# First mixer's attention: scaled probabilities, stationary values in two column tiles, branches summed in PSUM, compression by column tiles

**Profiler page.** One profiled execution on the slowest core, in us unless ns is written; L12 is line 12 of the kernel. 1 busy time (PEld: TensorE's weight loads), 2 busy tenths in 40 slices (PEclk: granted clock), 3 DMA queues, 4 the chain that ended last, 5 costly groups with the idle time before them and its releaser, 6 DMA issues.

```text
span 3159.8 us, 34800 instructions
## 1 busy us (share of the span) xinstructions
PE 3013.9 (95%) x15222; PEld 1846.6 (58%) x15222; DVE 845.0 (27%) x1717; ACT 402.2 (13%) x1031; POOL 177.9 (6%) x247
## 2 busy tenths in 40 slices
PE   7789999889999999999997999989999999989998
PEld 5667777564333333333333777576777777576776
DVE  5735554742000000000001332152332101152002
ACT  4420002431000000000000000130000000131000
POOL 6300002500000000000000000000000000000000
PEclk9789999889999999999998999999999999999999
DMA  5228984404999999999996763513763444513442
GB/s 188 94 90 290 328 291 158 148 1 166 369 392 351 377 392 353 377 393 352 375 395 249 253 226 125 194 54 133 253 227 127 165 147 132 187 54 133 136 150 93
DMA packets 266290, 704.59 MB, mean 223 GB/s; under 512 B 9286, under 2 KB 132439, under 8 KB 241556
## 3 DMA queue, kind: packets, MB, share of 16 engines
q1 hardware_dynamic: 225072, 622.38, 53.8%
q10 hardware_dynamic: 38036, 75.61, 6.8%
q0 software_dynamic: 3024, 4.31, 0.5%
HBM read 698.06 MB, written 1.05 MB: 221 GB/s over the span
## 4 chain that ended last, share of the span: by engine, by line
PE 88%; DVE 7%; DMA 2%; ACT 2%; issue 1%; DVEq 0%; POOL 0%; SPq 0%; ACTq 0%
PE PS L1786 86%; DVE M L1252 1%; DMA ring<-in_moe_w_up_dram 1%; DMA ring<-in_w_in_dram 1%; PE PS L2164 1%; PE PS L1998 1%; DVE SM L1385 0%; DVE SM L1669 0%; DVE PS L1383 0%; PE PS L1812 0%; ACT R L990 0%; ACT R L671 0%; DVE PS L1666 0%; PE PS L2372 0%; DVE SM L1073 0%
## 5 line engine op out<-in xcount | busy, mean ns | idle before, releaser
L1786 PE MATMUL PS<-XT,ring 128*128 128x256 f32 x4480 | 1005.5, 384 | 11.5 <-ACT GS L970 7.9
L1786 PEld LDWEIGHTS PS<-XT,ring 128*128 128x128 f32 x4480 | 860.4, 193 | 176.7 <-issue 55.8
L1786 PE MATMUL PS<-ring,R 128*32 128x256 f32 (+2 forms) x3616 | 718.6, 489 | 0.6 <-ACT R L879 0.6
L1786 PEld LDWEIGHTS PS<-ring,R 128*32 128x32 f32 (+2 forms) x3616 | 291.7, 137 | 366.8 <-issue 330.5
L1786 PE MATMUL PS<-ring,GS 128*64 128x512 f32 (+3 forms) x2048 | 301.3, 543 | 1.1 <-ACT XT L899 0.8
L1786 PE MATMUL PS<-ring,KZ 128*64 128x512 f32 (+3 forms) x2048 | 301.5, 543 | 0.1
L1137 DVE TENSOR_TENSOR QT<-QT,PS 128x256 f32<-128x256 f32 x116 | 48.9, 421 | 828.3 <-ACT QT L730 828.3
L1786 PEld LDWEIGHTS PS<-ring,GS 128*64 128x64 f32 (+1 forms) x2048 | 100.0, 123 | 196.8 <-issue 191.7
L1786 PEld LDWEIGHTS PS<-ring,KZ 128*64 128x64 f32 (+1 forms) x2048 | 99.8, 123 | 196.0 <-issue 191.5
L1786 PE MATMUL PS<-ring,XT 128*128 128x512 f32 (+2 forms) x512 | 199.5, 552 | 1.2 <-ACT XT L694 1.2
L730 ACT ACTIVATE QT<-PS 128x256 f32<-128x256 f32 x116 | 44.5, 384 | 1093.1 <-PE PS L1786 1093.1
(11 more groups left out here) (323 smaller groups left out, 1866.8 us busy)
## 6 DMA issues: line engine op xcount, KB each, us to landing
ring<-in_moe_w_gate_dram SPq DMA_DIRECT2D x32, 2048.0 KB, 11.0
ring<-in_moe_w_up_dram SPq DMA_DIRECT2D x32, 2048.0 KB, 10.8
ring<-in_moe_w_down_dram SPq DMA_DIRECT2D x32, 2048.0 KB, 10.8
ring<-in_moe_w_gate_dram SPq DMA_DIRECT2D x32, 1536.0 KB, 11.2
ring<-in_moe_w_up_dram SPq DMA_DIRECT2D x32, 1536.0 KB, 6.9
ring<-in_moe_w_down_dram SPq DMA_DIRECT2D x32, 1536.0 KB, 8.9
ring<-in_ffn_wg_dram SPq DMA_DIRECT2D x44, 1024.0 KB, 5.4
ring<-in_ffn_wu_dram SPq DMA_DIRECT2D x44, 1024.0 KB, 8.0
```

The costliest lines, as they stand in the source:

```text
L1786: return e.matmul(o, lhsT, rhs, start=first, stop=last)
```

**Old kernel.**

| | us |
|---|---|
| median of 3 runs | 3164.19 (3156.39 to 3166.11) |
| the profiled execution's own time | 3161.57 |
| its span | 3159.8 |
| TensorE matmul busy | 3013.9 (95%) |
| VectorE busy | 845.0 (27%) |
| ScalarE busy | 402.2 (13%) |
| GpSimd busy | 177.9 (6%) |
| share of the chain that ended last | TensorE 88%, VectorE 7%, DMA 2%, ScalarE 2% |

**Task.**

```python
q, k_c, v_c, k_s, v_s, k_w, v_w, g_logit, u = jnp.split(h @ w_in[layer], split_points, axis=-1)
q = rope_partial(rms_norm(q, q_norm_g[layer]), positions)
k_cmp = compress_blocks(k_c, cmp_pos_k[layer], cmp_w1_k[layer], cmp_w2_k[layer])
k_cmp = rope_partial(rms_norm(k_cmp, k_norm_g[layer, 0]), pos_cmp)
v_cmp = compress_blocks(v_c, cmp_pos_v[layer], cmp_w1_v[layer], cmp_w2_v[layer])
...
gates = jax.nn.sigmoid(g_logit).reshape(b, s, N_HEADS, N_BRANCH)
attn_out = nsa_attention(q, k_cmp, v_cmp, k_slc, v_s, k_win, v_w, gates)
conv_out = conformer_conv(u, conv_w[layer], conv_b[layer], conv_ln_g[layer], conv_ln_b[layer])
x = x + jnp.concatenate([attn_out, conv_out], axis=-1) @ w_out[layer]
```

**Change tried.** The factor 1/8 of the scores moves into the gain of the queries. The probabilities are multiplied by gate over sum before they are transposed. The values become the stationary operand, 64 columns at a time, in the upper or lower half of the columns of TensorE; all three branches add up in one PSUM bank per half of tokens, with channels on the partitions, from which the output's operand is copied. The compression takes the windows as stationary operand, in four column tiles of 32, copies the result out and adds the four parts up by a product with a folding matrix. The swapped keys come from products with other output partitions instead of VectorE copies. The order changes too: of the projections, of the windows' copies (ahead of the first head norm), of the groups (second half of tokens first, compressed last), of the layer norm's steps, and of the output's products of the convolution's channels.

```diff
-CB = LN[:, 0:960].rearrange("p (q m n) -> p q m n", q=2, m=16)
+CB = LN[:, 0:1024].rearrange("p (q m n) -> p q m n", q=2, m=16)
+HIDS = LN[:, 3328:3584]
+PROJ = ((0, 1), (1, 1), (0, 0), (0, 2), (1, 0), (1, 2))
-GROUPS1 = [(b, kind, v) for kind in (1, 0, 2) for b in range(2) for v in range(2)]
+GROUPS1 = [(1, kind, v) for kind in (1, 2) for v in range(2)] + [(0, kind, v) for kind in (1, 2) for v in range(2)]
+GROUPS1 += [(b, 0, v) for b in range(2) for v in range(2)]
...
 # GpSimd
+e.tensor_scalar(G12[:, 0:8, :], bc(QKG[:, l, 0, :], [P, 8, 64], (1,)), 0.125, None, MUL).then_inc(s_pool.sem, 1)
...
 # ScalarE
+e.wait_ge(*s_hp(st, 1))
+e.activation(HIDS, PS[:, 2, 0:256], ACT.Copy).then_inc(s_hids.sem, 1)
+taps(4)
 for b in range(2):
     e.wait_ge(*s_qT(st, b + 1))
     e.activation(QT[:, 0:4, b * P:b * P + P], PS[:, 4 + b, :].rearrange("p (c n) -> p c n", c=4),
                  ACT.Copy).then_inc(s_q.sem, 1)
-taps(8)
...
 for i in range(12):
     exps(i)
     if i >= 2:
         copies(i - 2)
...
 for b in range(2):
-    e.wait_ge(*s_oT(st, b + 1))
-    e.activation(MT[:, 0:4, b * P:b * P + P], PS[:, 4 + b, :].rearrange("p (c n) -> p c n", c=4),
+    e.wait_ge(*s_pv(st, 10 + 2 * b))
+    e.activation(MT[:, 0:4, b * P:b * P + P], PS[:, 6 + b, :].rearrange("p (c n) -> p c n", c=4),
                  ACT.Copy).then_inc(s_oTc.sem, 1)
...
 # VectorE
-e.tensor_reduce(mx, s4[:, :, 0:nk], AX, MAX, negate=True).then_inc(*v.up())
-e.wait_ge(*v.last())
-e.tensor_scalar(mx, mx, 0.125, None, MUL).then_inc(s_mx.sem, 1)
+e.tensor_reduce(mx, s4[:, :, 0:nk], AX, MAX, negate=True).then_inc(s_mx.sem, 1)
...
+def scaled(i):
...
+    e.wait_ge(*s_ex(st, i + 1))
+    e.reciprocal(cf, cf).then_inc(*v.up())
...
+        e.tensor_tensor(cf, cf, gv, MUL).then_inc(*v.up())
+    p4 = PB[:, i % 2, :].rearrange("p (j n) -> p j n", j=4)[:, :, 0:nk]
+    e.wait_ge(*v.last())
+    e.tensor_tensor(p4, p4, bc(cf, [P, 4, nk], (2,)), MUL).then_inc(s_pn.sem, 1)
...
 for i in range(12):
     soft(i)
-    if i >= 2:
-        copies(i - 2)
-    if i >= 3:
-        evacuate(i - 3)
+    if i >= 1:
+        scaled(i - 1)
...
 # TensorE
-        w = mm(PS[:, 3, 32 * q:32 * q + 30], w1[:, m, :], CB[:, q, m, :], m == 0, m == 15)
+        j = m % 4
+        w = mm(PS[32 * j:32 * j + 32, 2, q * P:q * P + P], CB[:, q, m, :], w1[:, m, :], m < 4, m >= 12)
+w.then_inc(s_hp.sem, 1)
+e.wait_ge(*s_hids(st, 1))
+for q in range(2):
+    w = mm(PS[:, 3, 32 * q:32 * q + 32], HIDS[:, q * P:q * P + P], C[:, CE:CE + 32], True, True)
 w.then_inc(s_hid.sem, 1)
...
-e.wait_ge(*s_q(st, 2))
-e.wait_ge(*s_cadd(st, 76))
-e.wait_ge(*s_own(st, 2))
-for ch in range(4):
-    w = mm(PS[:, 5, 0:256], ones, Y[:, ch, :], ch == 0, ch == 3)
-w.then_inc(s_lnm.sem, 1)
...
 def values(i):
...
-    for j in range(4):
-        h = 4 * u + j
-        for kc in range(nkc):
-            w = mm(PS[:, B, h * 64:h * 64 + 64], PTB[0:kp, i % 2, kc * 512 + j * P:kc * 512 + j * P + P],
-                   vv, kc == 0, kc == nkc - 1)
+    for kc in range(nkc):
+        e.wait_ge(*s_pta(st, PT1[i] + kc + 1))
...
+        for r in range(2):
+            w = mm(PS[64 * r:64 * r + 64, 6 + b, 256 * u:256 * u + 256], vv,
+                   PTB[0:kp, i % 2, kc * 512 + 256 * r:kc * 512 + 256 * r + 256],
+                   kind == 1 and kc == u == 0, kind == 0 and u == 1)
     w.then_inc(s_pv.sem, 1)
...
 for i in range(12):
     scores(i)
     if i >= 2:
         turn_p(i - 2)
     if i == 2:
+        e.wait_ge(*s_cadd(st, 76))
+        e.wait_ge(*s_own(st, 2))
+        e.wait_ge(*s_k(st, 8))
+        for ch in range(4):
+            w = mm(PS[:, 6, 0:256], ones, Y[:, ch, :], ch == 0, ch == 3)
+        w.then_inc(s_lnm.sem, 1)
+    if i >= 3:
+        values(i - 3)
...
+    if i == 9:
+        e.wait_ge(*s_conv(st, 1))
...
+    if i in (9, 10):
+        out(1, i - 9, range(4, 8))
+    if i == 11:
+        e.wait_ge(*s_ex(st, 11))
+        out(0, 0, range(4, 6))
 turn_p(10)
 values(9)
-e.wait_ge(*s_conv(st, 1))
-e.wait_ge(*s_ex(st, 11))
-out(0, range(4, 8))
+out(0, 0, range(6, 8))
 turn_p(11)
 values(10)
 e.wait_ge(*s_ex(st, 12))
-out(1, range(4, 8))
+out(0, 1, range(4, 8))
 values(11)
-e.wait_ge(*s_pta(st, 10))
-for b in range(2):
-    e.wait_ge(*s_oa(st, 3 + b))
-    for c in range(4):
-        w = e.transpose(PS[:, 4 + b, c * P:c * P + P], OA[:, b, c * P:c * P + P], ident)
-    w.then_inc(s_oT.sem, 1)
```

More of the change, by code:

```diff
@@ L30 @@
 CE = CR + 384
-NCONST = CE + 8
+NCONST = CE + 32
 CAP = 96
@@ L317, in build @@
         s_gel = signal("s_gel", mix1=1)
+        s_hp = signal("s_hp", mix1=1)
+        s_hids = signal("s_hids", mix1=1)
         s_kc = signal("s_kc", mix1=1)
@@ L334, in build @@
         s_pT = signal("s_pT", mix1=16, mix2=16)
-        s_ptv = signal("s_ptv", mix1=6, mix2=8)
-        s_pta = signal("s_pta", mix1=10, mix2=8)
+        s_ptv = signal("s_ptv", mix2=8)
+        s_pta = signal("s_pta", mix1=16, mix2=8)
+        s_pn = signal("s_pn", mix1=12)
         s_pv = signal("s_pv", mix1=12, mix2=8)
-        s_o = signal("s_o", mix1=6, mix2=8)
-        s_oa = signal("s_oa", mix1=4)
+        s_o = signal("s_o", mix2=8)
         s_own = signal("s_own", mix1=2)
@@ L422, in plan_mix1 @@
                 rg.plan(("up", st, f), s_up(st, 4))
-            for n, f in enumerate((1, 0, 2)):
-                rg.plan(("win", st, f), s_pj(st, n + 4))
-            rg.plan(("cmp", st), s_hid(st, 1), parts=2)
+            for f, n in ((1, 2), (0, 5), (2, 6)):
+                rg.plan(("win", st, f), s_pj(st, n))
+            rg.plan(("cmp", st), s_hp(st, 1), parts=2)
             for h in range(2):
@@ L469, in build, with score_bank @@
         PT1 = np.cumsum([0] + NKC1).tolist()
-        PA1 = np.cumsum([0] + [(i >= 6) + (n == 2) for i, n in enumerate(NKC1)]).tolist()
+        def score_bank(i):
+            if i < 4:
+                return PS[:, 2 * (i % 2):2 * (i % 2) + 2, :].rearrange("p k (j n) -> p (k j) n", j=2)
+            return PS[:, i % 2, :].rearrange("p (j n) -> p j n", j=4)
         block = ctx.enter_context(nc.Block())
@@ L601, in mix1 @@
                 e.memset(HP[:, :, 0:30], 0.0).then_inc(s_pool.sem, 1)
-                e.memset(KZC, 0.0).then_inc(s_pool.sem, 1)
+                e.memset(KZC, 0.0)
+                e.memset(CB[:, :, :, 30:32], 0.0).then_inc(s_pool.sem, 1)
                 e.memset(KZ[:, :], 0.0).then_inc(s_pool.sem, 1)
                 e.wait_ge(s_small, N_SMALL)
-                for lo, n, gi in ((0, 8, 0), (8, 2, 2), (10, 2, 3)):
+                e.tensor_scalar(G12[:, 0:8, :], bc(QKG[:, l, 0, :], [P, 8, 64], (1,)), 0.125, None, MUL).then_inc(s_pool.sem, 1)
+                for lo, n, gi in ((8, 2, 2), (10, 2, 3)):
                     e.tensor_copy(G12[:, lo:lo + n, :], bc(QKG[:, l, gi, :], [P, n, 64], (1,))).then_inc(s_pool.sem, 1)
@@ L785, in mix1 @@
                     e.activation(CACT[:, 1, :], CACT[:, 0, :], ACT.Sigmoid).then_inc(s_csig, 1)
-                for b in range(2):
-                    projected(b, 1)
-                    taps(8)
[L789 to L793, removed]
+                for n in range(6):
+                    projected(n)
+                    if n % 2:
+                        if n > 1:
+                            squared(n // 2 - 1)
+                        taps((8, 4, 0)[n // 2])
+                    else:
                         taps(8)
                 e.activation(GT, PRB[:, :, 1280:1304], ACT.Sigmoid).then_inc(s_gt.sem, 1)
-                taps(8)
+                e.wait_ge(*s_hp(st, 1))
+                e.activation(HIDS, PS[:, 2, 0:256], ACT.Copy).then_inc(s_hids.sem, 1)
+                taps(4)
                 for b in range(2):
@@ L810, in mix1 @@
                     e.activation(KZ1[64:128, k, 0, 1, :], PS[64:128, B, 256:512], ACT.Copy).then_inc(s_k.sem, 1)
+                    taps(6)
+                assert len(done) == len(TAPS)
                 e.wait_ge(*s_gelu(st, 1))
                 e.activation(HB[:, 62:124], HB[:, 62:124], ACT.Sigmoid, scale=2.0 * 0.7978845608028654).then_inc(s_gels.sem, 1)
-                e.wait_ge(*s_lnm(st, 1))
-                e.activation(MEAN, PS[:, 5, 0:256], ACT.Copy, scale=1.0 / 512).then_inc(s_lnc.sem, 1)
                 def exps(i):
@@ L845, in mix1 @@
                         copies(i - 2)
-                    if i == 0:
+                    if i == 2:
+                        e.wait_ge(*s_lnm(st, 1))
+                        e.activation(MEAN, PS[:, 6, 0:256], ACT.Copy, scale=1.0 / 512).then_inc(s_lnc.sem, 1)
+                    if i == 3:
                         e.wait_ge(*s_lns(st, 1))
@@ L1308, in mix1 @@
                                 w.then_inc(s_cb.sem, 1)
+                head_norm(0)
                 if l == 0:
@@ L1316, in mix1 @@
                 rotate(1)
[L1317 to L1322, removed]
                 x, u = HB[:, 0:62], HB[:, 62:124]
@@ L1367, in compressed_turned @@
                     e.wait_ge(*s_kcT(st, 1))
[L1368 to L1371, removed]
```

(155 more changed lines are left out.)

84 lines of the change are left out of this document (30 added, 54 removed).

**Effect.** The kernel now needs 0.8% less time.

| | before | after |
|---|---|---|
| median, us | 3161.3 (4 runs, 3156.39 to 3166.11) | 3134.93 (4 runs, 3133.51 to 3140.26) |
| the profiled execution's own time, us | 3161.57 | 3140.26 |
| its span, us | 3159.8 | 3138.4 |
| TensorE matmul busy, us | 3013.9 | 2972.0 |
| VectorE busy, us | 845.0 | 837.4 |

The ratio is 0.992, with an interval of 0.9898 to 0.9941: 26.4 us less. To see where, I cut the mixer at three instructions: its first product, the first mask on the scores (VectorE), and the first of the last 32 output product instructions (TensorE); in the second run also the first product of the expert router, which ends the stage.

A forecast was written before the change was run, and what follows sets the result against it. The prediction took all three engines to set the mixer's end in turn, TensorE at half clock. Start 9 us plus attention 10 us gave 19 per run, 38 in all, from 3160: 3126 us, range 3102 to 3148 (8 in 10).

The forecast's parts named there:

- two terms of the start: Start of the attention: the compression cut from 13.8 to 5 us plus 2 us, and its window copies about 5 us earlier.
- The added scaling: Attention: scaling the probabilities on VectorE adds 1.2 us for the 1024-element groups, in the chain of every group.
- The start: Stretch before the scores: they begin some 12 us earlier, of which 9 us per run is counted because ScalarE's taps hold back copies.
- the shorter compression: Before the scores: four column tiles with 32 weight columns take 5 us instead of 13.8, plus 2 us for copy and fold.
- the earlier copies of its windows: Before the compression: the window copies go ahead of VectorE's head norm, about 5 us earlier.
- what the forecast mentioned in passing: Start of the attention: the sum over taps no longer stands ahead of the scores; no separate size given.
- The reading of the "issue" time: Before the scores: 5.92 us of "issue" in the chain was read as GpSimd's last tap sums.
- The attention: Cheaper value products and a shorter tail, less the added scaling: net 10 us per run.
- The value products: Attention: 96 plus 32 instructions, 21.6 us busy, fall to about half in time.
- tail: End of the attention: branch evacuations, additions and the output's two transposes go, 2 us of that at the tail.
- The forecast's slower outcome: Attention: scaling lengthens 12 groups by 2 us each, half clock through output products adds 14 us: about 3178 us; slower: 0.04.
- What follows starts earlier by as much: Both stages behind the mixers, bound by TensorE or weights, start earlier by as much as the mixers gain.

**Why the prediction was right, and what it mis-sized.**

Forecast: 3126 us, 3102 to 3148; measured: 3134.93 us, faster by 26.4 us where 38 were forecast. The direction was right, and so were the two places, the start of the attention and the attention itself. What the sum credited inside them was in part wrong, and that the total came out as near as it did owes something to luck: two terms of the start were worth nothing alone, and one of some 5 us per run in the attention was not in the sum.

The main cause of the gain is a change of order in the attention of both runs, and after it cheaper products. The layer norm's sum over the convolution's channels, which waits for GpSimd's last tap sum, no longer stands ahead of the scores: put back there alone, it made the program 9.3 us longer (3144.23 us, on a chip where the kernel before took 3161.05), 4.7 us per run. The output's products of the convolution's channels stand among the last groups: 4.65 to 5.0 us per run. The cheaper value products, with the transposes they save, are worth 3.6 us. In the first run these add up to 13.4 of the 14.65 us gained. In the second run the changed kernel met TensorE's lower clock in the third group's scores, for 2.95 us, which none of these three variants met there; at equal clock they add up to 15.7 of 16.9 us. The added scaling costs 2.3 to 2.7 us, so some 3.6 to 3.9 us come from parts that were not tried alone (the order of the groups, the branch sums leaving VectorE), if the terms add up. Apart from the 9.3 us, these figures are the mixers' times in one profiled execution of each kernel.

- **The start: 9 us forecast, 3.0 and 6.8 measured, and for another reason.** The step credited the shorter compression (7 us forecast with copy and fold, 3.1 measured) and the earlier copies of its windows with starting the scores 12 us earlier, until VectorE's norms set the start. With the compression put back alone the program took 3132.28 us, with the order of the copies put back alone 3136.45 (both on a chip where the kernel before took 3164.89): neither is worth anything measurable alone. What moved the start is what the forecast mentioned in passing: with the layer norm's sum put back ahead of the scores, the mask came 8.4 to 8.6 us later (1.7 of the 8.6 by the clock) and the program took 3144.23 us. The reading of the "issue" time as GpSimd's last tap sums was right. But GpSimd was no limit: it sat idle for 16.35 us ahead of its last nine sums, since ScalarE had its last taps behind copies that waited for other engines. The scores began 6.6 and 10.4 us earlier, but the first mask still waits for ScalarE's last taps, and so gained 3.6 us less than the scores. Those taps ended no sooner: the last tap sum came at 93.8 and now 94.0 us into the second run, and at 87.8 and now 91.2 us into the first.
- **The attention: 10 us forecast, 11.7 and 7.1 measured.** The value products halved as forecast (21.6 to 11.0 us busy), and the two parts together, products and tail, were worth 3.6 us per run: with the old orientation alone put back the mixers were 3.65 and, at equal clock, 3.56 us longer. The forecast took the scaling to stand in the chain of every group; with nearly all of it left out the mixers were 2.3 to 2.7 us shorter, for 6.4 us of VectorE's work. The place of the output's products was not in the sum at all, and is the attention's largest term: put back behind the groups, they cost 4.65 to 5.0 us, 0.8 us of it in waits and the rest by the clock.
- **The half clock did matter, in another place.** The forecast's slower outcome had the lower clock last through the output products and add 14 us. It did not: the last 32 of their instructions took 14.00 us, against 13.90 before. The clock counted in the compressed groups. With the output products behind them these ran at a granted clock of 0.50 up to 666 us; with the first eight instructions among them TensorE was at 1.00 from 661 us on. The third group's scores, 3.78 us where 1.99 is possible, are what the lower clock still costs.
- **What follows starts earlier by as much: right to the router** (28.7 us). In the profiled execution the expert stage then took 995.6 us, against 990.4 before and 989.1 to 993.1 in five variants with the same code for it.

**What to carry to other kernels.**

A product that gets shorter in a place where another engine sets the next step is worth nothing: here 64 instructions went from 11.09 to 1.96 us, and the program gained nothing. Ask which wait ends last behind it. Where one engine's work for another stands behind copies that themselves wait, as ScalarE's last taps do here, try it ahead of them; that was not tried. Dense products can be worth more among sparse ones than behind them: here TensorE's clock rose with them, for what stood beside them too.

**What the runs showed of the hardware.**

- The same 8 score instructions took 3.78 us at the lower of TensorE's clock levels (granted 0.50, 1.2 GHz) and 1.99 us at the higher (1.00, 2.4 GHz). In the second run of the mixer, where the 16 score instructions ahead ran at the higher level (3.69 us), TensorE then sat idle for 5.67 us and the lower level followed; where those ran in part at the lower level (5.83 us), it sat idle for 2.95 us and the higher one followed. A stretch of the same work took 11.35 us in the one case and 8.40 us in the other.
- 64 instructions with 32 weight columns in four column tiles and 128 moving columns took 1.96 us at a granted clock of 1.00; with 128 weight columns and 30 moving ones 11.09 us at 0.63, and 13.83 us at 0.50.
- A multiplication on VectorE inside the chain of eight groups, 7.7 us busy, cost 2.3 to 2.7 us of time where 6.4 us of it were left out; the rest did not show in the mixer's time.
